# Prompt and decode step of a two-layer hybrid trunk: rotary swap by a matrix product, order of two weight chunks, place of one value product

**Profile.** How to read it: one execution, slowest core, us unless ns; L and a number is a source line. 1 busy time by engine, 2 the same in 40 slices (tenths; PEclk the granted TensorE clock), 3 DMA queues, 4 the chain that set the end, 5 groups by cost and what they waited for, 6 DMA issues and landing times. The chain is left out here.

```text
span 1282.2 us, 25368 instructions
## 1 busy us (share of the span) xinstructions
PE 1186.6 (93%) x9191; PEld 749.0 (58%) x9191; DVE 485.5 (38%) x1491; ACT 426.2 (33%) x1080; POOL 200.0 (16%) x337
## 2 busy tenths in 40 slices
PE   4899999999999799999997999999998979889996
PEld 1677754766767457477875555555554434444455
DVE  2543033444412501022203666556565323333334
ACT  3322113233310420011011656656665223333452
POOL 0000000000000101012002222222223423434300
PEclk8899999999989899999898999999999889989998
DMA  9655543203071302125005767766676989898972
GB/s 382 250 198 197 197 164 91 119 1 132 1 271 66 144 1 73 68 74 186 3 1 207 247 219 260 263 226 224 225 244 193 343 291 310 302 311 283 344 266 75
DMA packets 96440, 238.77 MB, mean 186 GB/s; under 512 B 12602, under 2 KB 50620, under 8 KB 91836
## 3 DMA queue, kind: packets, MB, share of 16 engines
q1 hardware_dynamic: 74076, 169.14, 37.5%
q0 software_dynamic: 22240, 68.02, 15.0%
HBM read 227.57 MB, written 17.05 MB: 191 GB/s over the span
## 5 line engine op out<-in xcount | busy, mean ns | idle before, releaser
L405 PE MATMUL ps<-arena,wring 128*128 128x288 f32 x1664 | 427.3, 413 | 3.7 <-DMA wring<-in_weights 2.2
L405 PEld LDWEIGHTS ps<-arena,wring 128*128 128x128 f32 x1664 | 315.4, 192 | 102.4 <-issue 14.1
L1628 POOL DMA_DIRECT2D arena<-in_cmp_pages x128 | 70.1, 548 | 276.8 <-PE ps L1793 100.5
L414 PE MATMUL ps<-wring,arena 128*128 128x512 f32 x192 | 92.0, 614 | 7.1 <-ACT arena L1366 7.1
L1721 DVE CUSTOM_DVE_ANT_0 wring<-ps,wring 128x128 f32<-128x128 f32 (+3 forms) x128 | 57.6, 488 | 72.4 <-PE ps L1650 71.0
L2186 DVE CUSTOM_DVE_ANT_1 arena<-ps,small 128x512 f32<-128x512 f32 x64 | 44.3, 693 | 93.1 <-PE ps L2105 93.0
L2162 ACT ACTIVATE arena<-arena 128x512 f32<-128x512 f32 (+1 forms) x88 | 57.0, 648 | 67.4 <-DVE arena L2202 67.4
L1713 ACT ACTIVATE wring<-ps 128x128 f32<-128x128 f32 (+3 forms) x128 | 49.1, 436 | 86.8 <-PE ps L1673 86.8
L1699 ACT ACTIVATE wring<-wring 128x128 f32<-128x128 f32 (+3 forms) x128 | 70.7, 559 | 8.6 <-DVE wring L1721 8.5
L2173 ACT ACTIVATE arena<-ps 128x512 f32<-128x512 f32 x72 | 43.0, 598 | 87.0 <-PE ps L2126 87.0
L1786 PE MATMUL ps<-arena 128*32 128x256 f32 x1024 | 69.5, 389 | 0.0
(11 more groups left out here) (396 smaller groups left out, 1572.9 us busy)
## 6 DMA issues: line engine op xcount, KB each, us to landing
wring<-in_weights SPq DMA_DIRECT2D x27, 2048.0 KB, 11.0
arena<-in_cmp_pages SPq DMA_DIRECT2D x128, 256.0 KB, 3.4
arena<-in_cmp_pages POOLq DMA_DIRECT2D x128, 256.0 KB, 4.4
wring<-in_kv_pages SPq DMA_DIRECT2D x64, 256.0 KB, 9.3
wring<-in_kv_pages POOLq DMA_DIRECT2D x64, 256.0 KB, 6.9
arena<-in_kv_pages SPq DMA_DIRECT2D x50, 256.0 KB, 7.3
arena<-in_kv_pages POOLq DMA_DIRECT2D x50, 256.0 KB, 7.1
arena<-in_out_tiles SPq DMA_DIRECT2D x12, 512.0 KB, 7.9
```

The costliest lines, as they stand in the source:

```text
L405: last = pe.matmul(out[:, 0:HT], w[:, k, ct * P:ct * P + P], moving[k][:, half * HT:half * HT + HT], start=(k == 0), stop=(k == KT - 1))
L414: last = pe.matmul(main, tokens, w[:, k, :], start=(k == 0), stop=(k == KT - 1))
L1628: eng.dma_start(cring[q % CR][:, 2 * half + j, :], v["cmp_pages"][bass.ds(ids[2 * d + j], 1)] .rearrange("o p c -> (o p) c")).then_inc(c_i ...
```

**Old kernel.**

| what | value |
|---|---|
| median of three runs | 1283.88 us (1277.65 to 1284.17) |
| the profiled execution, its own time | 1283.88 us |
| its span in the trace | 1282.2 us |
| TensorE (PE) busy, share of the span | 1186.6 us, 93% |
| VectorE, ScalarE, GpSimd busy | 485.5, 426.2, 200.0 us |
| mean granted TensorE clock | 0.964 |
| PE busy from 500 to 640 us (projection of layer C) | 140.00 of 140.00 us, granted clock 0.96 |
| PE busy from 79 to 107 us (projection of layer A) | 28.00 of 28.00 us, granted clock 1.00 |
| PE busy from 690 to 990 us (prompt attention) | 284.48 of 300.00 us, granted clock 0.99 |
| weight chunks: size, median from issue to landing | 2048 KB, 11.0 us |

**Computes.**

```
# layer A
m = einsum('bd,de->be', silu(c), ada_w) + ada_b          # shift, scale, gate
xi = rmsnorm(x) * (1 + scale) + shift
[pool x | pool gate | q, k | v | o | z | i, f] = xi @ w_in
q, k = silu(causal_conv(q, k))
...
# layer C
[q | cmp k,v | sel k,v | win k,v | gates | z] = xi @ w_in
def rope_partial(x, pos):                                # on q, sel k and win k
    x1, x2 = xf[..., :half], xf[..., half:ROPE_DIM]      # half = 8
    out = concatenate([x1*cos - x2*sin, x2*cos + x1*sin, xf[..., ROPE_DIM:]])
...
p = softmax over the keys (selected, window, compressed); o = sum of gate * (p @ v)
```

**Patch.** Three things change. The order of chunks in layer A was q/k first half, conditioning, q/k second half, conditioning; it becomes both q/k halves, then both conditioning chunks. The rotary swap is no longer done by DMAs: TensorE multiplies each of the 12 tiles by a 128 x 128 permutation matrix, into PSUM banks 6 and 7, one unit after the tile's own, and VectorE reads the product from there in two pieces. In prompt attention the value product of step i-3 stood ahead of the transpositions of step i-2 (and of the filling work in slot "a") at every ninth step; it now stands behind them there too, as at all other steps.

```diff
--- before.py
+++ after.py
@@ -202,7 +202,7 @@
     o = 2 * 512
     ada_a, ada_c = (np.split(v[x + "_ada_w"][0], 6, axis=1) for x in "ac")
     v_, o_, z_ = (a[:, o + 1024 + 512 * n:o + 1536 + 512 * n] for n in range(3))
-    cols = ada_a[0:4] + [a[:, o:o + 512], ada_a[4], a[:, o + 512:o + 1024], ada_a[5]] + [a[:, 0:512], ada_c[0], a[:, 512:1024], ada_c[1]]
+    cols = ada_a[0:4] + [a[:, o:o + 1024]] + ada_a[4:6] + [a[:, 0:512], ada_c[0], a[:, 512:1024], ada_c[1]]
     cols += [v_, ada_c[2], o_, ada_c[3], z_, ada_c[4], ada_c[5]]
     cols += [v["a_w_out"][0]]
     kc, vc, ks, vs, kw, vw = (kv_columns(c, 1024 + 256 * n) for n in range(6))
@@ -230,7 +230,7 @@
 
 
 
-W_ADA_A, W_QK, W_POOL, W_GATE, W_V, W_O, W_Z = (0, 1, 2, 3, 5, 7), 4, 8, 10, 12, 14, 16
+W_ADA_A, W_QK, W_POOL, W_GATE, W_V, W_O, W_Z = (0, 1, 2, 3, 6, 7), 4, 8, 10, 12, 14, 16
 W_ADA_C, W_OUT_A = (9, 11, 13, 15, 17, 18), 19
 W_CC, W_KK, W_VV, W_Q, W_ZC, W_END = 21, 22, 23, 24, 26, 28
 
@@ -300,9 +300,7 @@
 
 
         ada_a, ada_c = [(w, "A", n) for n, w in enumerate(W_ADA_A)], [(w, "A", n) for n, w in enumerate(W_ADA_C)]
-        plan_a = ada_a[0:4]
-        for half in range(2):
-            plan_a += [(W_QK + 2 * half, "F", 4 * half + n) for n in range(4)] + ada_a[4 + half:5 + half]
+        plan_a = ada_a[0:4] + [(W_QK + n // 4, "F", n) for n in range(8)] + ada_a[4:6]
         plan_a += [(W_POOL, "F", n) for n in range(4)] + ada_c[0:1] + [(W_GATE, "F", n) for n in range(4)] + ada_c[1:2]
         plan_a += [(None, "N", 0)]
         plan_a += [(W_V, "T", n) for n in range(5)] + ada_c[2:3] + [(W_O, "F", n) for n in range(4)] + ada_c[3:4]
@@ -774,7 +772,7 @@
                 n_parts = [0]
 
                 def conv_silu(i):
-                    j = i - pos_a[W_QK, 0] - 3
+                    j = i - pos_a[W_QK, 0] - 2
                     if 0 <= j < KT:
                         act.wait_ge(conv_done, j + 1)
                         act.activation(qk[:, j, :], cv[:, j % 2, :], ACT.Silu).then_inc(conv_free, 1)
@@ -856,7 +854,7 @@
                     main, samp = banks("a", i)
                     act.wait_ge(proj_done, u0 + i + 1)
                     s8 = samp[:, TP - HT:HT].rearrange("p (b t) -> p b t", b=NB)
-                    if chunk in (W_QK, W_QK + 2):
+                    if chunk in (W_QK, W_QK + 1):
                         act.activation(qkE[:, index, 3:3 + HT], main[:, 0:HT], ACT.Copy)
                         act.activation(qkE[:, index, 3 + HT:CL], samp[:, 0:TP - HT], ACT.Copy)
                         last = act.activation(qkE[:, index, CL:].rearrange("p (b j) -> p b j", b=NB)[:, :, 3:CS], s8, ACT.Copy)
@@ -907,7 +905,7 @@
 
                 def conv(i):
 
-                    dve.wait_ge(proj_evac, u0 + pos_a[W_QK + i // 4 * 2, i] + 1)
+                    dve.wait_ge(proj_evac, u0 + pos_a[W_QK + i // 4, i] + 1)
                     if i >= 2:
                         dve.wait_ge(conv_free, i - 1)
                     y = cv[:, i % 2, :]
@@ -1270,7 +1268,6 @@
         ktmpP = pooled_[:, 0:4 * NC_P].rearrange("p (c n) -> p c n", c=4)
         gates3_ = pooled_[:, 520:520 + NB * 48]
         in_d, swapped, roped, set_up = sem("in_d"), sem("swapped"), sem("roped"), sem("set_up")
-        turn_zero = sem("turn_zero")
         gate_sum, gate_sig, qblk_done = sem("gate_sum"), sem("gate_sig"), sem("qblk_done")
         rope_unit = [5, 6, 7, 8] + list(range(14, 22))
         rope_tile = [kk[:, n, :] for n in range(4)] + [qT[:, n, :] for n in range(8)]
@@ -1301,15 +1298,6 @@
                 pool.memset(kcP, 0.0)
                 pool.memset(w1b, 0.0)
                 pool.memset(w2b, 0.0).then_inc(set_up, 1)
-                pool.memset(t2, 0.0).then_inc(turn_zero, 1)
-                pool.wait_ge(turn_zero, 1)
-                for n in range(12):
-                    pool.wait_ge(proj_evac, u0c + rope_unit[n] + 1)
-                    if n:
-                        pool.wait_ge(roped, n)
-                    for o in (0, DH):
-                        pool.dma_start(t2[o:o + 8, :], rope_tile[n][o + 8:o + 16, :]).then_inc(swapped, 16)
-                        pool.dma_start(t2[o + 8:o + 16, :], rope_tile[n][o:o + 8, :]).then_inc(swapped, 16)
 
             @block.tensor
             def _(pe):
@@ -1322,6 +1310,15 @@
                         pe.wait_ge(nC.h_sample, 1)
                     if i == 5:
                         pe.wait_ge(in_d, 48)
+
+                def swap(i):
+                    if i - 1 in rope_unit:
+                        n = rope_unit.index(i - 1)
+                        pe.wait_ge(proj_evac, u0c + i)
+                        if n:
+                            pe.wait_ge(roped, n)
+                        pe.matmul(ps[:, 6, :], cc_("swap"), rope_tile[n][:, 0:TP], start=True, stop=True)
+                        pe.matmul(ps[:, 7, 0:NS], cc_("swap"), rope_tile[n][:, TP:NT], start=True, stop=True).then_inc(swapped, 1)
 
                 def prompt_compressed(i):
                     if i == AT_POOL:
@@ -1355,7 +1352,11 @@
                                                  start=True, stop=True)
                         last.then_inc(pe_p, PE2.one("vc"))
 
-                project(pe, "c", plan_c, [hC[:, k, :] for k in range(KT)], narrow, between=prompt_compressed, ready=lambda i, _: ready(i))
+                def after_unit(i):
+                    swap(i)
+                    prompt_compressed(i)
+
+                project(pe, "c", plan_c, [hC[:, k, :] for k in range(KT)], narrow, between=after_unit, ready=lambda i, _: ready(i))
 
             @block.scalar
             def _(act):
@@ -1438,9 +1439,12 @@
                 for n in range(12):
                     s = 1.0 if n < 4 else DH ** -0.5
                     tile = rope_tile[n]
-                    dve.wait_ge(swapped, 64 * (n + 1))
+                    dve.wait_ge(swapped, n + 1)
                     dve.drain()
-                    dve.scalar_tensor_tensor(out=t2, in0=t2, scalar=s, in1=cc_("tok_sin"), op0=ALU.mult, op1=ALU.mult)
+                    dve.scalar_tensor_tensor(out=t2[:, 0:TP], in0=ps[:, 6, :], scalar=s, in1=cc_("tok_sin")[:, 0:TP],
+                                             op0=ALU.mult, op1=ALU.mult)
+                    dve.scalar_tensor_tensor(out=t2[:, TP:NT], in0=ps[:, 7, 0:NS], scalar=s, in1=cc_("tok_sin")[:, TP:NT],
+                                             op0=ALU.mult, op1=ALU.mult)
                     dve.scalar_tensor_tensor(out=tile, in0=tile, scalar=s, in1=cc_("tok_cos"), op0=ALU.mult, op1=ALU.mult)
                     dve.drain()
                     dve.tensor_tensor(tile, tile, t2, ALU.add).then_inc(roped, 1)
@@ -1538,17 +1542,13 @@
 
         in_pm = sem("in_prompt_masks")
         pe_a, act_a, dve_a = sem("pe_attn"), sem("act_attn"), sem("dve_attn")
-        def values_first(i):
-            return i and i % SU == 0
-
         names = ["sc0", "sc1"]
         for i in range(U + 3):
             if i < U and is_tile[i]:
                 names += [("s", i)]
             if 2 <= i < U + 2:
-                turns = [("t", i - 2, h) for h in heads_of(i - 2)]
-                names += [("pv", i - 3)] + turns if values_first(i) else turns
-            if i >= 3 and not values_first(i):
+                names += [("t", i - 2, h) for h in heads_of(i - 2)]
+            if i >= 3:
                 names += [("pv", i - 3)]
         PE3 = Order(names)
         names = ["cexp0"]
@@ -2317,13 +2317,11 @@
                 for i in range(U + SU):
                     if i < U and is_tile[i]:
                         prompt_scores(pe, i)
-                    if values_first(i) and i < U + 3:
-                        prompt_values(pe, i - 3)
                     pe_fill(pe, i // SU, i % SU, "a")
                     if 2 <= i < U + 2:
                         prompt_turn(pe, i - 2)
                     pe_fill(pe, i // SU, i % SU, "b")
-                    if 3 <= i < U + 3 and not values_first(i):
+                    if 3 <= i < U + 3:
                         prompt_values(pe, i - 3)
                     pe_fill(pe, i // SU, i % SU, "c")
                 for i in range(NJ):
```

**Outcome.** The edit cost 1.5% of the run time.

The changed kernel took 1300.85 us (median), the kernel before 1281.36 us in the same comparison: a ratio of 1.015, 95% interval 1.0119 to 1.018, so about 19 us slower (19.2 us by the ratio, 19.5 us by the medians).

The account below looks back on a forecast made before the run. The prediction took TensorE to bound the kernel at all three places and summed 1283.9 + 12.4 (pairs) + 5 (ring) + 3.5 (value product) = 1304.8 us. It expected 1304 us, range 1295 to 1312 us.

Parts of the forecast that it names:

- TensorE bounds it, the DMAs taken away bring nothing: At all three places TensorE was fully busy in fixed order; added work is paid, DMAs removed off its path bring nothing.
- 12 pairs at 1.03 us each, 12.4 us: Rotary swap: 12 added pairs of products, 512 and 64 columns, cost TensorE 1.03 us each, 12.4 us, none hidden.
- One starved load of the ring, said to be 5 us: Layer A: chunk 8, sent after chunk 5, has 4.8 us of work before it; TensorE waits 3 to 7, say 5 us.
- a remark: Outside the sum: a dip of the granted clock after the new wait may take a few us.
- The value product behind the wait, 3.5 us: Prompt attention: moved behind the wait for pooled rows, the product leaves about 0.5 us more idle at 7 steps, 3.5 us.
- The decode stage might give a few us back: Later stages start later by as much; some transfers prefetched for the decode stage may give a few us back.
- The sum: Whole kernel: 1283.9 us plus 12.4 (pairs), 5 (starved ring) and 3.5 us (value product) makes 1304.8 us.

**Why the prediction was right, and which term fell short.**

The kernel was forecast to be slower than 1283.9 us, at 1304 us with a range of 1295 to 1312 us; it took 1300.85 us against 1281.36 us before (ratio 1.015, interval 1.0119 to 1.018). The main cause is that TensorE, which has no slack where the change acts, was given 12 more pairs of products: with the rotary swap alone moved to TensorE the kernel was 1.0104 times as long (1.007 to 1.0138), about 13 us of the 19.

- **TensorE bounds it, the DMAs taken away bring nothing: right.** The projection of layer C took 241.45 us before, 253.89 us with the swap alone moved, and 253.91 us when the DMAs stayed and 12 pairs of products with unused results were added. The DMA route kept VectorE waiting 104.3 us in all, and no time of TensorE hung on it. That the whole kernel gains nothing from the missing DMAs is shown less sharply: 1.0104 (1.007 to 1.0138) with the swap moved, 1.0088 (1.0055 to 1.012) with the pairs added.
- **12 pairs at 1.03 us each, 12.4 us: right to within 0.6 us.** A pair starts 1.03 us ahead of the next product, and the stretch grew by 12.4 us against the profile before. Against four other kernels that leave the swap as it was (240.89 to 240.92 us) it grew by 13.0 us, so that the agreement to 0.1 us is partly luck.
- **One starved load of the ring, said to be 5 us: right in kind, part of its price missing.** Weight chunk 8 goes into the slot of the ring that chunk 5 leaves, and is sent when chunk 5 has been used up; only 4.8 us of work then stand before its first use. TensorE waited 3.44 us for it; it took 8.0 us to land. The prediction took its 7.7 to 12.2 us for a landing from a row that gives least, median and most, 7.7, 12.2 and 16.2 us; the wait came out near the low end because this load was near the fastest. With about 8 us of other work put between the two uses the chunk order cost nothing (ratio 1.0004, 0.9983 to 1.0025); with no work between them the wait was 7.85 us. So it is the distance between the last use of chunk 5 and the need for chunk 8 that costs, not the order itself. The sum had counted the wait alone, as 5 us, and left the clock to a remark: behind the wait twelve instructions took 4.63 us instead of 3.19 us (1.4 us), so wait and dip came to 4.8 us. That is near the 5 us forecast only because a wait shorter than forecast and a dip left out of the sum offset each other. From the first product of layer A's projection to the first of layer C's, the kernel with only the order changed took 410.58 us, and five kernels that do not starve the ring 402.1 to 405.1 us: 5.5 to 8.5 us more. Two later stretches of it ran at a clock of 0.95 where the kernel before had 1.00, 3.2 us together, but most kernels that do not starve have such a dip elsewhere (below). The time, 1.0034 times as long (1.0009 to 1.0059), 1.2 to 7.6 us, does not settle it.
- **The value product behind the wait, 3.5 us: right.** In prompt attention a short product was moved behind TensorE's wait for VectorE's pooled rows, at seven steps. With that part alone the seven waits grew from 5.2 to 8.2 us and the stage from 315.48 to 319.00 us, 3.5 us (318.50 us in the kernel with all changes). The time was 1.004 times as long (1.0012 to 1.0068). Ahead of the wait the product fills time that is idle otherwise.
- **The decode stage might give a few us back: not shown.** From its first score product to the end it took 283.0 us in the profile of before and 279.8 us in that of after, which looks like such a return. But six other profiles, all of kernels that leave this stage as it was and begin it between 1001.5 and 1013.9 us, gave 277.1 to 286.4 us. A difference of 3 us is within the scatter of that stage.
- **The sum: 20.9 us forecast, 19.2 us measured.** The three parts measured alone add up to a ratio of 1.0178, the whole is 1.015; with intervals of 0.003 on each the two agree, and whether the parts overlap a little stays open.

The Trainium skill, "TensorE: Matmul & The Clock Gate", Part 1, says that the array's clock is gated to half, 1.2 GHz, while TensorE is idle, and that activity releases it. In the run with no work between the last use of chunk 5 and the first of chunk 8, the trace agrees for the dip behind the wait: the granted clock is 0.50, the lower level, in the slice of 3 us in which work resumes after 7.85 us without any, and 1.00 again two slices later. The two dips in the mLSTM heads are another matter: the clock is 0.51 in a slice in which TensorE is busy 3.00 of 3.00 us. At these two places they stand in all three profiles of kernels that starve the ring, and in none of the five others. But four of those five have one at 228 to 234 us instead (0.81 and 0.63, TensorE busy 6.00 of 6.00 us, with the swap alone moved), and all eight have one between 324 and 345 us. So it was not shown that the starving brings dips about; it may only move them. What sets their place and number is open.

**What to carry to other kernels.**

Moving a small operation from an idle queue to the engine that bounds the stage costs its full time there, here some 13 us for 12 pairs of products. The 104.3 us that VectorE waited for the old path were no reason to move it; first ask who waits last. In a ring of weights, look at what lies between the last use of the chunk that frees a slot and the first use of the chunk that goes into it: here 4.8 us of work against a landing of 8 us cost a wait, and 8 us of work from elsewhere took it away. A short product in front of a wait is free and behind it is paid, so fill ahead of the waits, and measure it over the span of all of them rather than by one profiled span. Before a dip of the clock is put down to a change, look at the same stretch in several kernels without it: the one profile of before had one dip between 200 and 350 us, four others without a starved ring had two.

**What the runs showed of the hardware that was not expected.**

- The granted clock fell to 0.51 inside a stretch in which TensorE was busy 3.00 of 3.00 us, for about 1.6 us of lost time. Between 200 and 350 us the eight profiles show from one (the kernel before) to four such dips (no work between the last use of chunk 5 and the first of chunk 8), at places that differ between kernels.
- A wait of 3.3 us brought a clock of 0.82 and 0.61 in the two slices of 3 us at its end and behind it; one of 7.85 us brought 0.73, 0.50 and 0.63 in three. The price behind the wait was 1.4 us and 2.1 us.
- A 2 MB chunk sent into an idle queue took 8.0 us to land in the changed kernel, and 7.8 us in the kernel with no work between the last use of chunk 5 and the first of chunk 8.
